# Output projection, second norm and experts of a layer as one program, with the context tile first and the V sum of a tile kept in PSUM

### What does this kernel compute?

```python
D_MODEL = 1024
...
PEER_HEADS = 8
PEER_DQ = 256
PEER_HALF = PEER_DQ // 2
N_KEYS = 128
N_EXPERTS = N_KEYS * N_KEYS
PEER_TOPK = 16
...
def modulate(x, g, shift, scale):
    return rmsnorm(x, g) * (1.0 + scale) + shift
```

```python
def peer(h, w_q, subkeys, u_tab, v_tab):
    """PEER: 8 product-key retrieval heads over N_KEYS^2 single-neuron experts, top-16 per head."""
    B, L, D = h.shape
    T = B * L
    ht = h.reshape(T, D)
    q = (ht @ w_q).reshape(T, PEER_HEADS, 2, PEER_HALF)
    s = jnp.einsum('thpd,hpnd->thpn', q, subkeys).astype(jnp.float32)
    s1, i1 = lax.top_k(s[:, :, 0], PEER_TOPK)
    s2, i2 = lax.top_k(s[:, :, 1], PEER_TOPK)
    cand = (s1[..., :, None] + s2[..., None, :]).reshape(T, PEER_HEADS, PEER_TOPK * PEER_TOPK)
    cidx = (i1[..., :, None] * N_KEYS + i2[..., None, :]).reshape(T, PEER_HEADS, PEER_TOPK * PEER_TOPK)
    sc, pos = lax.top_k(cand, PEER_TOPK)
    eidx = jnp.take_along_axis(cidx, pos, axis=-1)
    gate = jax.nn.softmax(sc, axis=-1).astype(h.dtype)
    nt = T // PEER_TBLK
    xb = ht.reshape(nt, PEER_TBLK, D)
    eb = eidx.reshape(nt, PEER_TBLK, PEER_HEADS * PEER_TOPK)
    gb = gate.reshape(nt, PEER_TBLK, PEER_HEADS * PEER_TOPK)
    def expert_block(args):
        xi, ei, gi = args
        a = jax.nn.gelu(jnp.einsum('td,tkd->tk', xi, u_tab[ei]), approximate=False)
        return jnp.einsum('tk,tkd->td', gi * a, v_tab[ei])
    y = lax.map(expert_block, (xb, eb, gb))
    return y.reshape(B, L, D)
...
        xc = xc + g1c * yc
        xs = xs + g1s * ys
        hc = modulate(xc, norm2_g[l], sh2c, sc2c)
        hs = modulate(xs, norm2_g[l], sh2s, sc2s)
        xc = xc + g2c * peer(hc, peer_w_q[l], peer_subkeys[l], peer_u[l], peer_v[l])
        xs = xs + g2s * peer(hs, peer_w_q[l], peer_subkeys[l], peer_u[l], peer_v[l])
```

### What was edited?

The three phases of a layer's tail become one, `mix_and_peer`, written out without loops.

- Only tile 0 is projected, normed and turned before the first gather, and only two chunks of its queries are made before the first scores. The tail of the other tiles, 8 matmuls per group, the residuals, the norm, the transposes and the queries, is dealt out one small piece at a time to fixed rows of the gathers (a "row" is one u and one v gather of a tile).
- `first_of_peer` lists the loads that come before the phase. In layer 0 SP issues them all in the phase before (`hgrn_norm`); in layer 1 only half of w_out is loaded there and the rest when the phase starts.
- POOL issues u and v gathers in turn, one by one, with v ten rows behind u. The u ring has 6 slots, the v ring 5.
- The V sum stays in one pair of PSUM banks over the 128 rows of a tile. y is gated and added to x once per tile, five times per layer. DVE does that after the 14th dot of the next tile, and the next tile's first product waits for it.
- DVE's selection of the next unit's experts is cut into ten parts, one after each of ten dots. Dots and scores read the normed tokens and the queries directly; the two copies that ACT made per unit are gone.

The core of the diff:

```diff
+U_RING, V_RING = 6, 5
+LAG = 10
...
+def first_of_peer(s, m, a, l, w_out, one_half=True):
     def early(sp):
-        m.early.load(sp, 2, keys, a.peer_subkeys[l].rearrange("h s n k -> n (h s) k"))
-        for i in range(2):
-            m.early.load(sp, i, slots[i], columns(a.peer_w_q[l], i))
+        v, rows, D = peer_views(s, m), m.mod_rows[2 * l + 1], s.D
+        if one_half:
+            m.early.load(sp, 0, v.w_out[1], columns(w_out, 1))
+        m.early.load(sp, 1, v.w_out[0], columns(w_out, 0))
+        m.early.load(sp, 2, v.gain, a.norm2_g[l].partition_broadcast(P))
+        for st in range(2):
+            m.early.load(sp, 2, m.scale[:, st], rows[st, D:2 * D].partition_broadcast(P))
+        for st in range(2):
+            m.early.load(sp, 2, m.shift[:, st], rows[st, 0:D].partition_broadcast(P))
+        m.early.load(sp, 3, v.keys, a.peer_subkeys[l].rearrange("h s n k -> n (h s) k"))
+        for c in range(EARLY_CHUNKS):
+            m.early.load(sp, 4 + c // 3, v.w_first[c], query_chunks(a, l)[:, :, c])
...
+            context_chunk(EARLY_CHUNKS)
+            later_chunk(0)
+            later_chunk(1)
+            for c in range(EARLY_CHUNKS + 1, CHUNKS - 1):
+                context_chunk(c)
...
-            def gathers(pool, n, b, making):
-                hold(pool, S.index_ready, n + 1, S.pool_step)
-                for q in range(2):
-                    for j in range(HALF):
-                        hold(pool, S.dotted, 16 * n + 8 * q + j + 1 - SLOTS, S.pool_step)
-                        at = bass.IndirectOffsetOnAxis(index[:, b, 8 * q + j:8 * q + j + 1], 0)
-                        pool.indirect_dma_start(u_rows[:, j], None, u_table, at).then_inc(m.u_landed[j], 16)
-                    for j in range(HALF):
-                        hold(pool, S.multiplied, 16 * n + 8 * q + j + 1 - SLOTS, S.pool_step)
-                        at = bass.IndirectOffsetOnAxis(index[:, b, 8 * q + j:8 * q + j + 1], 0)
-                        pool.indirect_dma_start(v_rows[:, j], None, v_table, at).then_inc(m.v_landed[j], 16)
...
+            def u_row(i):
+                n, e = divmod(i, TOPK)
+                if e == 0:
+                    pool.wait_ge(S.index_ready, n + 1)
+                if i >= U_RING:
+                    pool.wait_ge(S.dotted, i - U_RING + 1)
+                at = bass.IndirectOffsetOnAxis(index[:, n % 3, e:e + 1], 0)
+                pool.indirect_dma_start(v.u[:, i % U_RING], None, u_table, at).then_inc(S.u_landed[i % U_RING], 16)
+            def v_row(i):
+                n, e = divmod(i, TOPK)
+                if i >= V_RING:
+                    pool.wait_ge(S.multiplied, i - V_RING + 1)
+                at = bass.IndirectOffsetOnAxis(index[:, n % 3, e:e + 1], 0)
+                pool.indirect_dma_start(v.v[:, i % V_RING], None, v_table, at).then_inc(S.v_landed[i % V_RING], 16)
+            pool.wait_ge(S.keysT_full, 4)
+            pool.wait_ge(S.cq_full, EARLY_CHUNKS)
+            for i in range(ROWS + LAG):
+                if i < ROWS:
+                    u_row(i)
+                if i >= LAG:
+                    v_row(i - LAG)
...
+            def product(i):
+                t, at = divmod(i, PER_TILE)
+                k, j = divmod(i, HALF)
+                if at == 0 and t > 0:
+                    pe.wait_ge(S.y_added, t)
+                pe.wait_ge(S.diag_ready, i + 1)
+                pe.wait_ge(S.v_landed[i % V_RING], 16 * (i // V_RING + 1))
+                for c in range(D // 512):
+                    mm = pe.matmul(y_bank[:, c], v.diag[:, k % 2, j], v.v[:, i % V_RING, c * 512:(c + 1) * 512],
+                                   start=(at == 0), stop=(at == PER_TILE - 1))
+                mm.then_inc(S.multiplied, 1)
+            every = list(range(KD))
+            mix(0, every)
+            mix(1, every)
+            m.early.wait(pe, 3)
+            for g, bank in enumerate(keys_banks):
+                for i in range(4):
+                    mm = pe.transpose(m.ps[:, bank, i * P:(i + 1) * P], v.keys[:, 4 * g + i], m.ident[:])
+                mm.then_inc(S.keysT_full, 1)
+            turn(0)
+            turn(1)
+            pe.wait_ge(S.hT_used, 2)
+            pe.wait_ge(S.keysT_used, 4)
+            for c in range(2):
+                context_query(c)
+            score(0)
+            for c in range(2, EARLY_CHUNKS):
+                context_query(c)
+            score(1)
+            for i in range(ROWS + LAG):
+                if i >= LAG:
+                    product(i - LAG)
+                n, e = divmod(i, TOPK)
+                if e == 10 and n + 2 < UNITS:
+                    score(n + 2)
+                if i < 8 * 2 * (T - 1):
+                    mix(2 + i // 8, [i % 8])
+                if 16 <= i and i // 16 < T and i % 16 in (6, 7):
+                    turn(2 * (i // 16) + i % 16 - 6)
+                if i % 8 == 2 and i // 8 < CHUNKS - EARLY_CHUNKS:
+                    context_query(EARLY_CHUNKS + i // 8)
+                if 0 <= i - LATER < 8 * CHUNKS:
+                    later_query((i - LATER) // 8, (i - LATER) % 8)
...
-            def add_y(n, b):
-                t, _ = tile_head(n)
-                row = m.x[:, bass.ds(t, 1), :].rearrange("p one d -> p (one d)")
-                stream = (t + 7) // 8
-                mod = m.gate[:, bass.ds(stream, 1), :].rearrange("p one d -> p (one d)")
-                share = y_banks[b].rearrange("p c n -> p (c n)")
-                hold(dve, S.multiplied, 16 * (n + 1), S.dve_step)
-                dve.tensor_tensor(share, share, mod, ALU.mult).then_inc(S.y_gated, 1)
-                hold(dve, S.y_gated, n + 1, S.dve_step)
-                hold(dve, S.y_added, n, S.dve_step)
-                dve.tensor_tensor(row, row, share, ALU.add).then_inc(S.y_added, 1)
...
+            def add_y(t):
+                share = y_bank.rearrange("p c n -> p (c n)")
+                if t == 0:
+                    dve.wait_ge(S.gate_landed, 32)
+                dve.wait_ge(S.multiplied, PER_TILE * (t + 1))
+                dve.tensor_tensor(share, share, m.gate[:, min(t, 1)], ALU.mult).then_inc(S.y_gated, 1)
+                dve.wait_ge(S.y_gated, t + 1)
+                dve.tensor_tensor(m.x[:, t], m.x[:, t], share, ALU.add).then_inc(S.y_added, 1)
+            m.early.wait(dve, 2)
+            for st in range(2):
+                dve.scalar_tensor_tensor(m.scale[:, st], m.scale[:, st], 1.0, v.gain, ALU.add, ALU.mult)\
+                    .then_inc(S.scaled, 1)
+            residual(0)
+            residual(1)
+            dve.wait_ge(S.scaled, 2)
+            scaled(0)
+            shifted(0)
+            for part in range(PARTS):
+                select(0, part)
+            finish_gate(0)
+            for i in range(ROWS):
+                n, e = divmod(i, TOPK)
+                dot(i)
+                if i % HALF == 0 and i > 0:
+                    weights(i // HALF - 1)
+                if e < PARTS and n + 1 < UNITS:
+                    select(n + 1, e)
+                if e == 12 and n + 1 < UNITS:
+                    finish_gate(n + 1)
+                if i % PER_TILE == 13 and i > PER_TILE:
+                    add_y(i // PER_TILE - 1)
...
+                if i % 8 == 1 and i > 1 and i // 8 <= 2 * (T - 1):
+                    residual(1 + i // 8)
+                if 16 <= i and i // 16 < T:
+                    if i % 16 == 4:
+                        scaled(i // 16)
+                    if i % 16 == 5:
+                        shifted(i // 16)
+            weights(ROWS // HALF - 1)
```

633 lines of the change are left out of this document (309 added, 324 removed).

### What did one profiled run look like?

The page is one execution under the profiler, slowest core; times in us unless marked ns, Lnnn a source line. Parts: engine busy times, 40 slices in busy tenths (PEclk is TensorE's granted clock), DMA queues, the critical chain, the costliest instruction groups (busy, mean ns, idle before and its releaser), DMA issues. The chain is left out here.

```text
span 5232.4 us, 51066 instructions
## 1 busy us (share of the span) xinstructions
PE 3918.3 (75%) x11340; PEld 1901.7 (36%) x11340; DVE 3046.2 (58%) x6901; ACT 1093.8 (21%) x2566; POOL 3138.9 (60%) x2832
## 2 busy tenths in 40 slices
PE   8986787787787666676678898877787666766675
PEld 3544754333333222232233443533333223322232
DVE  2014744766666666666651552666666666667665
ACT  1002212212221222122211242222222221222222
POOL 0003603777777777777760331477777777777775
PEclk9998888898898888888888799888889888888888
DMA  4126017999999999999992401899999999999997
GB/s 159 58 64 175 4 36 267 387 364 361 362 362 359 354 356 358 359 357 353 356 346 77 121 1 32 315 381 365 363 363 354 359 358 364 356 353 359 357 359 302
DMA packets 525836, 1482.66 MB, mean 283 GB/s; under 512 B 52901, under 2 KB 162597, under 8 KB 525513
## 3 DMA queue, kind: packets, MB, share of 16 engines
q0 software_dynamic: 369216, 1342.42, 68.7%
q1 hardware_dynamic: 154352, 138.22, 8.2%
q10 hardware_dynamic: 2080, 0.01, 0.0%
HBM read 1476.98 MB, written 3.48 MB: 283 GB/s over the span
## 5 line engine op out<-in xcount | busy, mean ns | idle before, releaser
L1303 PE MATMUL ps<-arena,mod_scale 128*128 128x512 f32 x5120 | 2472.0, 645 | 1030.4 <-ACT mod_scale L1240 1027.8
L1303 PEld LDWEIGHTS ps<-arena,mod_scale 128*128 128x128 f32 x5120 | 1051.5, 208 | 2414.9 <-issue 2324.7
L1190 POOL DMA_INDIRECT arena<-in_peer_u,small x1280 | 1381.3, 1079 | 726.3 <-issue 377.8
L1194 POOL DMA_INDIRECT arena<-in_peer_v,small x1280 | 1503.0, 1174 | 470.1 <-issue 317.8
L1390 DVE CUSTOM_DVE_ANT_0 arena<-arena 128x1024 f32<-128x1024 f32 x1280 | 1518.2, 1223 | 412.7 <-DMA arena<-in_peer_u,small 290.7
L1240 ACT ACTIVATE mod_scale<-ident,tail 128x128 f32<-128x128 f32 x1280 | 391.4, 388 | 82.3 <-DVE tail L1400 82.3
L1400 DVE TENSOR_TENSOR tail<-tail,small 128x8 f32<-128x8 f32 x160 | 27.0, 169 | 500.6 <-ACT tail L1236 499.9
L268 POOL TENSOR_TENSOR arena<-arena 2x512 f32<-2x512 f32 x12 | 15.5, 1294 | 464.4 <-ACT arena L260 464.4
L1236 ACT ACT_TABLE_LOAD x80 | 102.6, 1283 | 864.1 <-DVE tail L1390 863.9
L1228 ACT ACTIVATE arena<-ps 128x256 f32<-128x256 f32 x80 | 30.6, 382 | 1073.7 <-PE ps L1293 1073.7
L1313 PE MATMUL ps<-hT 128*128 128x512 f32 x512 | 231.6, 606 | 11.6 <-DMA hT<-in_peer_w_q 11.6
(11 more groups left out here) (221 smaller groups left out, 3611.4 us busy)
## 6 DMA issues: line engine op xcount, KB each, us to landing
hT<-in_w_mod SPq DMA_DIRECT2D x144, 256.0 KB, 3.8
arena<-in_peer_u,small POOLq DMA_INDIRECT x1280, 6.3
arena<-in_peer_v,small POOLq DMA_INDIRECT x1280, 6.4
arena<-in_even_w_in SPq DMA_DIRECT2D x8, 2048.0 KB, 8.9
arena<-in_peer_w_q SPq DMA_DIRECT2D x8, 2048.0 KB, 11.6
hT<-in_peer_w_q SPq DMA_DIRECT2D x32, 512.0 KB, 15.0
arena<-in_w_mod SPq DMA_DIRECT2D x6, 2048.0 KB, 8.5
arena<-in_odd_w_in SPq DMA_DIRECT2D x3, 2048.0 KB, 14.1
```

The costliest lines, as they stand in the source:

```text
L1190: pool.indirect_dma_start(u_rows[:, j], None, u_table, at).then_inc(m.u_landed[j], 16)
L1194: pool.indirect_dma_start(v_rows[:, j], None, v_table, at).then_inc(m.v_landed[j], 16)
L1303: mm = pe.matmul(y_banks[b][:, c], diag[:, q, j], v_rows[:, j, c * 512:(c + 1) * 512], start=(q == 0 and j == 0), stop=(q == 1 and j == HA ...
```

### How long did it take before?

| | |
|---|---|
| median of 3 runs | 5234.85 us (5233.25 to 5241.85) |
| the profiled execution, first to last instruction (its span) | 5232.4 us |
| the median above that span | 2.45 us |
| `mix` to first gather, layer 0 | 134.6 us (724.4 to 859) |
| `mix` to first gather, layer 1 | 134.7 us (3189 to 3323.7) |
| first gather to end of the experts, layer 0 | 1891.5 us |
| the same, layer 1 | 1887.5 us |
| mean granted clock of PE | 0.87 of 2.4 GHz |

### Did it help?

Run time went down by 7.5%.

The changed kernel takes 4839.1 us (median of 4 runs, 4829.6 to 4852.1), the kernel before 5234.8 us. The ratio is 0.9246, 95% interval 0.9227 to 0.9266.

A forecast was written before the change was run, and what follows sets the result against it. POOL's gathers, held up by DVE's dots, were taken to set the pace. The 5232.4 us span, less 177 for the fronts, plus 5 for the gather phases, gave 5060, plus 2.45 to the median: 5063 us; range 4850 to 5290.

The forecast's parts named there:

- The front: Stretch before each layer's first gather: a 41.4 us chain, saving 84 us in layer 0 and 93 in layer 1.
- The gather phase: POOL's pace decides: 65 us fixed plus 630 pairs of 2.90 us per layer, +5 us over both layers.
- I take 0.41: Gather phase: POOL's assumed loss to a dot, 0.41 us per pair of gathers, making a pair 2.90 us.
- rival 1: Gather phase: dots fall in step with landings, DMA sets the pace, 2.59 us per pair, 4673 us; chance 0.08.
- The tile boundary: Next tile's first product waits for y_added; POOL stalls 5.6 us, four times per layer, 22.4 us.
- The slack: v ring at a tile boundary: five slots cover 5 x 2.9 us less 7.8, leaving 6.7 us.
- Edits costed at nothing: Gather phase: dropped y additions and ACT copies, ring sizes, unrolled loops and the selection in ten parts change no time.
- The rule on the lock: Skill page: two-SBUF-input VectorE and SBUF-reading GpSimd instructions block each other; the prediction had only the gather lose, 5063 us.
- Rival 4: Gather phase: DVE's dots wait for gathers too, 3.27 us per pair, 5529 us; chance 0.03.
- rival 2: Gather phase: spread dots each catch a gather; break-even loss 0.55 us, at 0.75 the time is 5491 us; chance 0.17.
- rival 3: Gather phase: PE falls to its lower clock level between spread products, 3.43 us per product, about 5730 us; chance 0.02.
- rival 5: Front: the change doesn't save it; early loads late or holding the phase another 50 us a layer, 5165 us; chance 0.08.

The follow-up runs named there:

- the edit of the chunks: Changed kernel with the six early w_q chunks issued by SP when the phase starts, not in the phase before in layer 0: 4822.3 us.
- the second bank pair: Changed kernel with a second pair of PSUM banks for the V sum, used by odd tiles: 4758.8 us.
- In fours: Changed kernel with POOL issuing four u gathers, then four v gathers, v twelve rows behind u: 5096.3 us.
- with h in PSUM: Changed kernel with ACT copying h of each sample tile into PSUM, where the dots read it instead of SBUF: 4802.7 us.

### Why was the prediction wrong, step by step?

**What bounds the kernel: right.** POOL's gathers and the dots' hold on them set the pace before, and the queues could carry more than 360 GB/s: in layer 1's last tile they now carry 408. The window there, in the columns of the earlier trace rows:

```profile
4600.00:4790.00 190.00, 144.84 (x307) 51.62 (x307) 127.45 (x308) 37.67 (x103) 145.18 (x148) 1.00 1.03 408
```

**The front: right, 10 us too large.** -79 and -88 us for -84 and -93. The chain took 43.5 and 46.6 us for 41.4. SP's early issues held layer 0's start for some 13 us instead of 9.2, and the edit of the chunks shows them to be the cause. In both layers the two chunks of queries, costed at 3.7 us, took longer: 5.59 us in layer 0, from 760.93 on, and 5.68 in layer 1, behind PE's waits for the norm. PE's granted clock was 0.70 and 0.64 there; over the queries in the kernel before (827.6 to 842.3) it was 0.99. In layer 1 the scale factor began at 3024.0, 14.5 us after the start and about where I had put it. But in DVE's order it stands ahead of both residuals and not of the second one alone, so they ended 19.6 us after the start instead of 17.7; and ACT loaded a table (1.28 us) ahead of the square root, which I had not counted.

**The gather phase: the step that failed is "I take 0.41".** I took a dot's moment as random against the gathers, or as in bursts, and both give about 0.4. The dots are neither: each is released by the landing of a row that POOL itself has issued, and they fall in step, at a loss of 0.20 us. The 0.21 us between, times 1260 pairs, are 265 us of the sum; the boundaries, mis-sized the other way, take back 28. That was rival 1, with its mechanism and its direction, and I gave it 0.08, because landings scatter and the parts of the selection shift the dots. The scatter is still there, as wide as before (5.0 to 11.0 us, 6.7 in the median). But a gather that is held moves the later gathers, and this pushes dots back into step (44 of 85 cases with the hold, 7 of 156 without it), which I had not thought through. Rival 1 as priced (4673) went too far too: its T = 2.59 was not reached, as 0.20 us of loss was left (0.36 in tile 0), and the boundaries were dearer.

**The tile boundary: right in kind, mis-sized.** 5.6 us became 8.2 to 10.9 us, 72 us over eight boundaries instead of 45, and the second bank pair gave 80 back. The first product did start as soon as y was added, and at the lower clock that I had counted (3.78 us, clock 0.50). The slot came back 20.4 to 21.1 us after its gather's start at five of the eight boundaries, near the 20 of the sum, but 23.0 to 23.8 at three, where y ended 2 to 4 us later. The slack was mis-sized at nearly all: with shorter gathers POOL had used up the five slots after 12.6 to 13.3 us at six boundaries, not after 5 x 2.9 = 14.5.

**Edits costed at nothing.** In fours the gather phases are 24 us longer than before though additions, copies and loops are gone: the gathers take 70 us more, POOL's waits for products 53 us less, boundaries included. So no large gain of these edits shows; no run takes one of them back by itself. The parts of the selection were costed at nothing as well, and that was the other half of the mistake: they keep dots from piling up, and taken back alone they cost 370 us.

**The rule on the lock.** The hold that the Trainium skill's page "SBUF — State Buffer" ("Who interferes with whom") ties to a second SBUF input is the one seen: with h in PSUM the sample tiles' gathers are short. The dots still aren't blocked by gathers: at 4707.94 one starts inside a gather and takes its 1.22 us. Rival 4 is out. So are rival 2 (0.20 is far from 0.55), rival 3 (the granted clock of the phases rose from 0.85 to 0.98) and rival 5 (the fronts are 79 and 88 us shorter).

Left open is why the chain of small delays settles so well in some tiles (layer 1's last tile: 94 of 128 dots at 0.9 to 1.1 us, 2.63 us per pair) and less in others (layer 0's last tile: 62 of 128, 2.83); no run tells that apart.

### What carries over to other kernels?

When one engine's work is released by transfers that a second engine issues, and the first one's work in turn delays the second, don't price their meetings as random: ask how the delay moves the next meeting. A loop that pushes itself out of the way costs far less than the average over all phases, as long as nothing lets the work pile up. So look at what delays the releases (a long piece of other work) together with the order of the issues: here the gain was there only with both.
Before a cost is removed, see which wait ends next: the hold of the dots was 168 us in the sample tiles and removing it gave 36, as the DMA queues stood just behind it.

### What did the runs show of the hardware that was not expected?

A gather's hold by a dot vanishes when the dot's second operand is in PSUM: from 1.06 and 1.02 us to 0.97 and 0.99 us on average over all tiles. Indirect gathers of 512 KB, alternating between two tables, run for 190 us at 408 GB/s, at a DMA share of 1.03; that is 2.57 us per pair, and no kernel of this study with rows of full length held a whole tile, its boundary counted, under 2.58. The granted clock of PE stayed at 0.98 through phases in which PE worked on one product at a time; in the kernel before, with bursts of eight products and gaps of several us between them, it was 0.85 and 0.86.
